# Reordering the last mixer step of a conv + S5 decoder layer: the last gate projection behind the last state outputs, the last taps and gate products behind the last states

## The chip, the cores and the metric

The kernel runs on one Trainium2 chip with all 8 cores. The batch is split over the cores (one of the 8 prompts and 16 of the 128 decode sequences each); weights are read whole by every core, and the cores exchange nothing. The metric is the device time in microseconds (us) of the slowest core, median over runs.

## The reference

One layer with two parallel groups, then a SwiGLU block. Per core there are 2176 positions (2048 of a prompt, 8 x 16 of decoding), width 1024.

```
xn   = rmsnorm(x);  [B | C | xc | u] = xn @ w_in          # 512 columns each
conv : B * sum_k conv_w[k] * shift_k(C * xc)               # 3 taps
S5   : h_t = Lbar h_{t-1} + Bbar u_t ; z = gelu(Re(C h_t) + D u_t)
       ssm = z * sigmoid(z @ w_glu + b_glu)
x    = x + concat(conv, ssm) @ w_out
x    = x + (silu(rmsnorm(x) @ w_gate) * (rmsnorm(x) @ w_up)) @ w_down
y    = rmsnorm(x)          # also returned: last conv rows and last S5 states
```

## The kernel before

Each engine runs a program written out by hand in order; semaphores are the only link between engines. Positions are laid out as 8 phases of 272 columns (256 prompt blocks and 16 decode sequences), so that a state needs a scan over 256 blocks and everything within a block is a matmul. The stages on TensorE are: transposes of the normed input and the u projections; four mixer steps, one for each 128 channels; the GLU matmuls (`glu`, L393); the output projection (`w_out`, L404) with transposes of its normed result (L268); 22 x 5 gate and up tiles (L419); the down projection (L433).

The mixer steps are a software pipeline. For channel group j: `cx(j)` projects C and xc (L288), VectorE multiplies them into `VX` (`vx`). `taps(j, k)` adds two taps into `CA` (L831; ScalarE has put in the third). `bm(j)` projects B, five column chunks on PSUM banks 0 to 3, and waits for `taps(j, 0)` first; `mix(j, q)` (L821) multiplies chunk q with `CA` into `MIX[j]` and so frees the bank. `e_prompt(j)` (L310) puts the block inputs of the scan into banks 4 to 7. `scan_part(j, hk, part)` is the scan of half hk in five parts: 0 multiplies PSUM with cosine and sine (L845, L848), 1 adds (L851, L853), 2 scans (L860), 3 multiplies back (L865) while GpSimd makes the other product (`back`, L1087), 4 writes the states `Z` and the last state `ZPO` (L876, L879). `y_out(j)` (L375, L380) needs both halves; it forms eight outputs from u and `Z`, and ScalarE applies GELU (L593). `e_sample` (L326) is 256 small matmuls for the decode states, into banks 4 to 7, once the scan inputs of step 3 have been read; VectorE then makes `ZN` (L1002 to L1008).

In the last step (i = 3) there is no next group to prepare. TensorE runs `y_out(2)`, `bm(3)`, `e_sample`, `y_out(3)`, `glu`. VectorE puts `taps(3)` between part 3 and part 4 of the first scan half, and the five `mix(3, q)` between the parts of the second.

GpSimd issues the weight loads in order. After its last product (`back(3, 1)`) it issues `WGLU` (4 loads, L1154), then waits for `e_sample` (whose table's memory `WOUT` takes) and issues `WOUT` (8 loads, L1157), then waits for the end of `y_out(3)` and issues the first `WGU`. `w_out(0)` waits for all of `WOUT` (`e.wait_ge(*LDWO(7))`), while `glu` needs only `WGLU`. The sync queue (SP) is in order too: it loads tiles 2 and 3 of `X` after part 3 of the last scan half; waits for `mix(3, 4)`; stores the conv rows (`convo`), `zpo` and `zno`; and loads `G2B` and tiles 4 to 7 of `X`, which take the memory of `VX` and `CA`.

Of the kernel before, what the change touches and what calls it, by code (L numbers as in the profile page):

```python
# [80 lines left out]
def program(counts, known):  # L81
# [22 lines left out]
    with ExitStack() as st, nc.allow_non_contiguous_dma(reason="small param layouts"):  # L104
# [148 lines left out]
        def tensor(e):  # L253
# [25 lines left out]
            def proj(ring, m, q, by, key):  # L279
                lo, hi = CH5[q]  # L280
                i = SLOT[m]
                b = next(ring)
                if q == 0:
                    e.wait_ge(*LDW[i](m))
                for w in BK.turn(b, ("pj", m, q), by, key):
                    e.wait_ge(*w)
                for k in range(8):
                    mm = e.matmul(PSUM[:, b, 0:hi - lo], lhsT=WIN[i][:, k, :], rhs=XT[:, k, lo:hi],  # L288
                                  start=(k == 0), stop=(k == 7))
                mm.then_inc(PJ.sem, PJ.up((m, q)))  # L290

            def cx(j, q):
                proj(four, 8 + j, q, XCA, (j, q))
                proj(four, 4 + j, q, VXV, (j, q))

            def bm(j):
                e.wait_ge(*TPV((j, 0)))
                for q in range(5):
                    proj(four, j, q, MXV, (j, q))
# [17 lines left out]
            def e_sample():  # L317
                for k in range(4):
                    for w in BK.turn(4 + k, ("es", k), ZNV, "last"):
                        e.wait_ge(*w)  # L320
                for j in range(4):
                    for ri in range(2):
                        col = (ri * 4 + j) * 16
                        for s in range(8):
                            for k in range(4):
                                mm = e.matmul(PSUM[:, 4 + k, col:col + 16],  # L326
                                              lhsT=BLT[32 * k:32 * k + 32, j, 7 - s, ri, :],
                                              rhs=UB[j][32 * k:32 * k + 32, s * NC_ + NCP:(s + 1) * NC_],
                                              start=(s == 0), stop=(s == 7), tile_position=(32 * k, 0),
                                              skip_group_check=True)  # L330
                mm.then_inc(ES.sem, ES.up("es"))
# [31 lines left out]
            def y_out(j, ring):  # L363
                z = ZR[j % 2]
                e.wait_ge(*LV(("p1", j, 1)))
                e.wait_ge(*ZHA(("h", j)))
                if j == 0:
                    e.wait_ge(*KTA("last"))
                    e.wait_ge(*CHP("last"))
                for s in range(8):  # L370
                    b = next(ring)
                    for w in BK.turn(b, ("y", j, s), GEL, (j, s)):
                        e.wait_ge(*w)
                    for tau in range(s + 1):
                        e.matmul(PSUM[:, b, 0:NC_], lhsT=KT[:, j, tau, :],  # L375
                                 rhs=UB[j][:, (s - tau) * NC_:(s - tau + 1) * NC_], start=(tau == 0), stop=False,
                                 skip_group_check=True)
                    for ri in range(2):
                        for k in range(4):
                            mm = e.matmul(PSUM[32 * k:32 * k + 32, b, 0:NC_], lhsT=CH[:, 4 * j + k, s, ri, :],  # L380
                                          rhs=z[:, ri, k, :], start=False, stop=(ri == 1),
                                          tile_position=(0, 32 * k), skip_group_check=True)
                    mm.then_inc(YP.sem, YP.up((j, s)))
# [68 lines left out]
            for i in range(4):  # L452
# [3 lines left out]
                if i < 3:  # L456
# [1 line left out]
                        cx(i + 1, q)  # L458
                    e_prompt(i + 1)
                    cx(i + 1, 4)  # L460
            bm(3)
            e_sample()
            y_out(3, four)
            e.wait_ge(*LDGLU(3))
            for q in range(5):
                glu(q)
# [269 lines left out]
        def vector(e):  # L736
# [63 lines left out]
            def turn(j):  # L800
                e.wait_ge(*TBA(("a", j, 3)))
                e.tensor_scalar(out=t3(COS[j % 2]), in0=t3(SIN[j % 2]), scalar1=MAGIC, scalar2=MAGIC, op0=ADD,
                                op1=SUB).then_inc(TBV.sem, TBV.up(("r", j)))

            def vx(j, q):
                lo, hi = CH5[q]
                b = BK.of["pj", 4 + j, q]
                e.wait_ge(*PJ((4 + j, q)))
                e.wait_ge(*XCA((j, q)))
                if j == 1 and q == 0:  # L810
                    e.wait_ge(*TR((0, 16, 1)))
                if j >= 2 and q == 0:
                    e.wait_ge(*HAL(("o", j - 2)))
                e.tensor_tensor(out=flat(VX[j % 2])[:, 2 * NC_ + lo:2 * NC_ + hi], in0=PSUM[:, b, 0:hi - lo],  # L814
                                in1=XC[(5 * j + q) % 2][:, 0:hi - lo], op=MUL).then_inc(VXV.sem, VXV.up((j, q)))

            def mix(j, q):
                lo, hi = CH5[q]
                b = BK.of["pj", j, q]
                e.wait_ge(*PJ((j, q)))  # L820
                e.tensor_tensor(out=MIX[j][:, lo:hi], in0=PSUM[:, b, 0:hi - lo], in1=caf[j][:, lo:hi],  # L821
                                op=MUL).then_inc(MXV.sem, MXV.up((j, q)))

            def taps(j, k):
                vf = flat(VX[j % 2])
                if k == 1:
                    e.wait_ge(*HAL(("c", j)))
                    e.wait_ge(*CAA(j))
                else:
                    e.wait_ge(*TPV((j, 1)))  # L830
                e.scalar_tensor_tensor(out=caf[j], in0=vf[:, k * NC_:k * NC_ + 8 * NC_],  # L831
                                       scalar=PARA[:, A_CW + 3 * j + k:A_CW + 3 * j + k + 1], in1=caf[j], op0=MUL,
                                       op1=ADD).then_inc(TPV.sem, TPV.up((j, k)))
# [114 lines left out]
            for i in range(4):  # L948
                scan_part(i, 0, 0)
                if i:  # L950
                    vx(i, 4)
                    mix(i - 1, 0)
                    mix(i - 1, 1)
                scan_part(i, 0, 1)
                if i:
                    mix(i - 1, 2)
                scan_part(i, 0, 2)
                if i:
                    mix(i - 1, 3)
                    mix(i - 1, 4)  # L960
                scan_part(i, 0, 3)
                if 0 < i < 3:
                    turn(i + 1)
                if i == 3:
                    taps(3, 1)
                    taps(3, 0)
                scan_part(i, 0, 4)
                scan_part(i, 1, 0)
                scan_part(i, 1, 1)
                if i < 3:  # L970
                    vx(i + 1, 0)
                else:
                    mix(3, 0)
                    mix(3, 1)
                scan_part(i, 1, 2)
                if i < 3:
                    vx(i + 1, 1)
                else:
                    mix(3, 2)
                    mix(3, 3)  # L980
                scan_part(i, 1, 3)
                if i < 3:
                    taps(i, 1)
                    vx(i + 1, 2)
                else:
                    mix(3, 4)
                scan_part(i, 1, 4)
                if i < 3:
                    taps(i, 0)
                    vx(i + 1, 3)  # L990

            es = PSUM[:, 4:8, 0:128].rearrange("p k (r j b) -> p r j k b", r=2, j=4)
            z4 = lambda ri: ZN[:, ri, :, :].rearrange("p (j k) b -> p j k b", j=4)
            l8 = lambda t: t[:, :, 8].unsqueeze(2).to_broadcast([128, 16, 16])
# [4 lines left out]
            for ri, (c0, c1, op) in enumerate(((L9R, L9I, SUB), (L9I, L9R, ADD))):  # L999
                if ri:  # L1000
                    e.wait_ge(*ZNV(("s", 0)))
                e.tensor_tensor(out=s_a, in0=H0[:, 0, :, :], in1=l8(c0), op=MUL).then_inc(ZNV.sem, ZNV.up(("a", ri)))  # L1002
                e.tensor_tensor(out=s_b, in0=H0[:, 1, :, :], in1=l8(c1), op=MUL).then_inc(ZNV.sem, ZNV.up(("b", ri)))
                e.wait_ge(*ZNV(("b", ri)))
                e.tensor_tensor(out=ZN[:, ri, :, :], in0=s_a, in1=s_b, op=op).then_inc(ZNV.sem, ZNV.up(("s", ri)))
                e.wait_ge(*ZNV(("s", ri)))
                for j in range(4):
                    e.tensor_tensor(out=z4(ri)[:, j], in0=z4(ri)[:, j], in1=es[:, ri, j], op=ADD).then_inc(  # L1008
                        ZNV.sem, ZNV.up("last" if (ri, j) == (1, 3) else (ri, j)))

            for q in range(5):
                lo, hi = CH5[q]
# [323 lines left out]
```

## Time and profile before

| | |
|---|---|
| median of 3 runs | 843.32 us (842.7 to 843.86) |
| the profiled execution, device time | 844.2 us |
| its span, slowest core (core 0) | 842.7 us |
| spans of cores 1 to 7 | 838.7, 842.1, 839.1, 837.8, 840.7, 840.4, 839.2 us |
| mean granted TensorE clock, cores 0 to 7 | 0.977 to 0.986 of full |
| core 0: TensorE busy | 760.4 us (90%) |
| core 0: VectorE, ScalarE, GpSimd busy | 374.7, 257.0, 114.7 us |
| core 0: idle of TensorE ahead of `w_out` (L404) | 7.6 us |

The span is counted on the slowest core from its first to its last instruction; the device time of the same execution is 1.5 us more. Busy shares are averages over stages that differ; the last mixer step, the GLU and the start of `w_out` lie at 222 to 292 us of the span.

### The profile page before, as it was taken

The numbers are of one execution on the slowest core, as the hardware profiler recorded it, in microseconds if no ns is written. First come the engines' busy times: TensorE is split into PE (matmuls) and PEld (weight loads), VectorE is DVE, ScalarE is ACT, GpSimd is POOL, SyncE is SP. The second block draws the span as 40 slices with busy tenths as digits, with TensorE's granted clock in tenths as the row PEclk, the third lists the DMA queues.
The fourth block names the chain that finished last, engine by engine and source line by source line (L and its number), as shares of the span: only waits on it lengthen the run. The fifth ranks groups of instructions, "written<-read, shape, count | busy, mean of one in ns | idle before, by whom it ended". The sixth has DMA issues, their size and how long they took to land.

```text
span 842.7 us, 13103 instructions; the slowest of 8 cores (837.8 to 842.7 us)
## 1 busy us (share of the span) xinstructions
PE 760.4 (90%) x4876; PEld 394.6 (47%) x4876; DVE 374.7 (44%) x524; ACT 257.0 (30%) x486; POOL 114.7 (14%) x113
## 2 busy tenths in 40 slices
PE   0279986999887999899999999999999999999996
PEld 0136543555443355455555555555555444444442
DVE  3995368999973488522222222222222213323232
ACT  5467642445316344411111111111111111111211
POOL 4640562313140000001010100001010000000000
PEclk9989998999989899999999999999999999999998
DMA  8840211102049386624232232423221042342221
GB/s 212 220 142 2 33 19 26 29 12 61 4 95 225 118 289 216 163 38 75 39 62 52 43 71 38 76 38 65 48 48 29 1 150 100 118 132 101 100 77 74
DMA packets 24253, 72.50 MB, mean 86 GB/s; under 512 B 2944, under 2 KB 3840, under 8 KB 24192
## 3 DMA queue, kind: packets, MB, share of 16 engines
q0 software_dynamic: 10368, 24.12, 17.3%
q1 hardware_dynamic: 13536, 47.38, 16.9%
q8 instruction: 41, 0.67, 0.3%
q10 hardware_dynamic: 288, 0.17, 0.1%
q14 instruction: 20, 0.16, 0.1%
HBM read 77.60 MB, written 18.17 MB: 114 GB/s over the span
## 4 chain that ended last, share of the span: by engine, by line
PE 78%; DVE 9%; issue 5%; DMA 4%; ACT 1%; POOL 1%; DVEq 0%; ACTq 0%; POOLq 0%
PE PSUM L419 39%; PE PSUM L433 19%; PE PSUM L288 8%; PE PSUM L404 7%; DMA WOUT<-wout 3%; DVE XN L782 1%; PE PSUM L268 1%; DVE S L860 1%; DMA PARA<-para 1%; PE PSUM L343 1%; PE PSUM L310 1%; DVE S L848 1%; DVE S L865 1%; DVE CA L831 1%; PE PSUM L375 1%
## 5 line engine op out<-in xcount | busy, mean ns | idle before, releaser
L419 PE MATMUL PSUM<-XT,WGU 128*128 128x436 bf16 (+1 forms) x1760 | 325.6, 348 | 2.4 <-ACT SIL L723 2.4
L419 PEld LDWEIGHTS PSUM<-XT,WGU 128*128 128x128 bf16 x1760 | 172.3, 98 | 154.8 <-issue 4.5
L1044 DVE TENSOR_TENSOR ACT<-PSUM,SIL 128x436 bf16<-128x436 f32 (+1 forms) x110 | 67.1, 611 | 254.7 <-PE PSUM L419 252.8
L433 PE MATMUL PSUM<-WD,ACT 128*128 128x512 bf16 x748 | 161.6, 379 | 1.0 <-DVE ACT L1044 1.0
L288 PE MATMUL PSUM<-XT,WIN 128*128 128x436 bf16 (+1 forms) x640 | 126.1, 357 | 14.9 <-DVE VX L814 7.6
L723 ACT ACTIVATE SIL<-PSUM 128x436 f32<-128x436 f32 (+1 forms) x110 | 58.6, 534 | 260.7 <-PE PSUM L419 260.7
L433 PEld LDWEIGHTS PSUM<-WD,ACT 128*128 128x128 bf16 x748 | 73.1, 98 | 89.5 <-issue 1.4
L288 PEld LDWEIGHTS PSUM<-XT,WIN 128*128 128x128 bf16 x640 | 62.7, 100 | 75.4 <-issue 25.9
L404 PE MATMUL PSUM<-WOUT,MIX 128*128 128x512 bf16 x272 | 63.9, 392 | 7.6 <-DMA WOUT<-wout 7.6
L268 PE MATMUL PSUM<-IDB,XN 128*128 128x128 bf16 x272 | 23.4, 239 | 42.3 <-DVE XN L782 41.6
L1054 DVE TENSOR_TENSOR X1R<-PSUM,X1R 128x512 f32<-128x512 f32 x34 | 23.5, 692 | 84.5 <-PE PSUM L433 84.5
L487 ACT ACTIVATE JNK<-X1R 128x1024 bf16<-128x1024 f32 x17 | 18.0, 1058 | 138.4 <-DVE X1R L1054 138.4
L1073 POOL DMA_DIRECT2D WGU<-wgu x22 | 11.7, 531 | 348.8 <-PE PSUM L419 260.2
L404 PEld LDWEIGHTS PSUM<-WOUT,MIX 128*128 128x128 bf16 x272 | 26.7, 100 | 38.9 <-issue 11.8
L268 PEld LDWEIGHTS PSUM<-IDB,XN 128*128 128x128 bf16 x272 | 19.4, 107 | 48.4 <-issue 44.4
L782 DVE SCALAR_TENSOR_TENSOR XN<-XR,RS,G1B 128x1024 bf16<-128x1024 f32 x17 | 34.4, 2073 | 1.2 <-DVE RS L772 1.1
L1026 DVE TENSOR_TENSOR X<-PSUM,X 128x512 f32<-128x512 f32 x34 | 23.4, 688 | 22.7 <-PE PSUM L404 22.7
L1087 POOL TENSOR_TENSOR S<-S,SIN 128x1024 f32<-128x1024 f32 x8 | 19.9, 2485 | 89.9 <-DVE S L860 89.9
L487 ACT ACTIVATE XN<-X 128x1024 bf16<-128x1024 f32 x17 | 18.0, 1058 | 43.3 <-DVE X L1026 41.4
L504 ACT CAST XT<-PSUM 128x512 bf16<-128x512 f32 x43 | 23.6, 603 | 13.1 <-PE PSUM L268 13.0
L375 PE MATMUL PSUM<-UB,KT 128*128 128x272 bf16 x144 | 22.8, 286 | 2.6 <-DVE ZPO L879 2.0
L1059 DVE SCALAR_TENSOR_TENSOR YO<-X1R,RS,G3B 128x1024 f32<-128x1024 f32 x17 | 21.8, 1285 | 2.7 <-DVE RS L772 2.4
(131 smaller groups left out, 546.5 us busy)
## 6 DMA issues: line engine op xcount, KB each, us to landing
WGU<-wgu POOLq DMA_DIRECT2D x22, 512.0 KB, 5.1
XR<-x SPq DMA_DIRECT2D x17, 512.0 KB, 5.7
X<-x SPq DMA_DIRECT2D x17, 512.0 KB, 5.3
x_s<-X SPq DMA_DIRECT2D x17, 512.0 KB, 3.5
X1R<-x_s SPq DMA_DIRECT2D x17, 512.0 KB, 4.3
y<-YO SPq DMA_DIRECT2D x17, 512.0 KB, 2.9
WD<-wd POOLq DMA_DIRECT2D x22, 256.0 KB, 5.9
WIN<-win POOLq DMA_DIRECT2D x16, 256.0 KB, 6.9
```

Of the source, the lines that this page charges most:

```text
L268: mm = e.matmul(PSUM[:, b, kk * 128:(kk + 1) * 128], lhsT=XN[i][:, k * 128:(k + 1) * 128], rhs=IDB[:, :], start=True, stop=True)
L288: mm = e.matmul(PSUM[:, b, 0:hi - lo], lhsT=WIN[i][:, k, :], rhs=XT[:, k, lo:hi], start=(k == 0), stop=(k == 7))
L375: e.matmul(PSUM[:, b, 0:NC_], lhsT=KT[:, j, tau, :], rhs=UB[j][:, (s - tau) * NC_:(s - tau + 1) * NC_], start=(tau == 0), stop=False, skip ...
L404: mm = e.matmul(PSUM[:, b, :], lhsT=MIX[k][:, t * 128:(t + 1) * 128], rhs=WOUT[k][:, half * 512:(half + 1) * 512], start=(k == 0), stop=(k ...
L419: mm = e.matmul(PSUM[:, b, 0:hi - lo], lhsT=WGU[f % 3][:, gi, k, :], rhs=XT[:, k, lo:hi], start=(k == 0), stop=(k == 7))
L433: mm = e.matmul(PSUM[:, b, :], lhsT=ACT_[f][:, t * 128:(t + 1) * 128], rhs=WD[f][:, half * 512:(half + 1) * 512], start=(f == 0), stop=(f ...
L487: e.activation(out=junk, in_=x, func=AF.Square, accum_out=SS[ci][:, t:t + 1]).then_inc(SQ.sem, SQ.up((ci, t)))
L504: e.copy(out=XT[:, hh * 4:hh * 4 + 4, t * 128:(t + 1) * 128], in_=PSUM[:, b, :].rearrange("p (k c) -> p k c", k=4)).then_inc(XTA.sem, XTA. ...
L723: e.activation(out=SIL[n % 2][:, 0:hi - lo], in_=PSUM[:, b, 0:hi - lo], func=AF.Silu).then_inc(SLA.sem, SLA.up((f, q)))
L782: e.scalar_tensor_tensor(out=XN[u % 4][:, :], in0=XR[u % 6][:, :], scalar=RS[0][:, u:u + 1], in1=G1B[:, :], op0=MUL, op1=MUL).then_inc(XNV ...
L1044: e.tensor_tensor(out=ACT_[f][:, lo:hi], in0=PSUM[:, b, 0:hi - lo], in1=SIL[(5 * f + q) % 2][:, 0:hi - lo], op=MUL).then_inc(ACV.sem, ACV. ...
L1054: e.tensor_tensor(out=xs, in0=PSUM[:, b, :], in1=xs, op=ADD).then_inc(Y1V.sem, Y1V.up((t, half)))
```

## The change

On TensorE `bm(3)` moves from ahead of `e_sample` to behind `y_out(3)`. On VectorE the two `taps(3)` and the five `mix(3, q)` move from among the scan parts of step 3 to behind the `ZN` work. Nothing is added or removed; the programs of ScalarE, GpSimd and SP stay as they are.

```diff
@@ tensor
-            bm(3)
             e_sample()
             y_out(3, four)
+            bm(3)
             e.wait_ge(*LDGLU(3))
             for q in range(5):
                 glu(q)
@@ vector
                 scan_part(i, 0, 3)
                 if 0 < i < 3:
                     turn(i + 1)
-                if i == 3:
-                    taps(3, 1)
-                    taps(3, 0)
                 scan_part(i, 0, 4)
                 scan_part(i, 1, 0)
                 scan_part(i, 1, 1)
                 if i < 3:
                     vx(i + 1, 0)
-                else:
-                    mix(3, 0)
-                    mix(3, 1)
                 scan_part(i, 1, 2)
                 if i < 3:
                     vx(i + 1, 1)
-                else:
-                    mix(3, 2)
-                    mix(3, 3)
                 scan_part(i, 1, 3)
                 if i < 3:
                     taps(i, 1)
                     vx(i + 1, 2)
-                else:
-                    mix(3, 4)
                 scan_part(i, 1, 4)
...
                     e.tensor_tensor(out=z4(ri)[:, j], in0=z4(ri)[:, j], in1=es[:, ri, j], op=ADD).then_inc(
                         ZNV.sem, ZNV.up("last" if (ri, j) == (1, 3) else (ri, j)))
+            taps(3, 1)
+            taps(3, 0)
+            for q in range(5):
+                mix(3, q)
```

On TensorE, between the end of `y_out(2)` (its last rows carry `Z_85` and `UB_54`) and `e_sample` (`BLT`), the program has this piece of difference:

```order
 L375 MATMUL PSUM<-UB_54,KT 128x272 x8
 L380 MATMUL PSUM<-Z_85,CH 32x272 x8
-L288 MATMUL PSUM<-XT,WIN_102 128x436 x32
-L288 MATMUL PSUM<-XT,WIN_102 128x432 x8
 L326 MATMUL PSUM<-UB_52,BLT 128x16 x64
 L326 MATMUL PSUM<-UB_53,BLT 128x16 x64
```

The 40 matmuls of `bm(3)` no longer stand ahead of `e_sample`. On the same engine at the end of `y_out(3)` (`Z_86`, `UB_55`), ahead of the GLU:

```order
 L375 MATMUL PSUM<-UB_55,KT 128x272 x8
 L380 MATMUL PSUM<-Z_86,CH 32x272 x8
+L288 MATMUL PSUM<-XT,WIN_102 128x436 x32
+L288 MATMUL PSUM<-XT,WIN_102 128x432 x8
 L393 MATMUL PSUM<-MIX_48,WGLU 128x436
```

They stand there now, and the GLU comes after them. On VectorE, from part 3 of the first scan half of step 3 on, the program before is (`CA_109` is `CA` of step 3, `MIX_47` is `MIX[3]`):

```order
L865 TENSOR_TENSOR S_96<-S_95,COS_92 128x1024
L831 SCALAR_TENSOR_TENSOR CA_109<-VX_66,PARA,CA_109 128x2176 x2
L876 TENSOR_TENSOR Z_86<-S_96,S_97 128x2x255
...
L853 TENSOR_TENSOR S_97<-S_95,S_96 128x512
L821 TENSOR_TENSOR MIX_47<-PSUM,CA_109 128x436 x2
L860 SCALAR_TENSOR_TENSOR S_95<-RR,S_97 128x256 x4
L821 TENSOR_TENSOR MIX_47<-PSUM,CA_109 128x436 x2
L865 TENSOR_TENSOR S_96<-S_95,COS_92 128x1024
L821 TENSOR_TENSOR MIX_47<-PSUM,CA_109 128x432
```

and from the end of part 1 of the second half on it is now:

```order
L853 TENSOR_TENSOR S_97<-S_95,S_96 128x512
L860 SCALAR_TENSOR_TENSOR S_95<-RR,S_97 128x256 x4
L865 TENSOR_TENSOR S_96<-S_95,COS_92 128x1024
L876 TENSOR_TENSOR Z_86<-S_96,S_97 128x2x255
...
L996 TENSOR_TENSOR ZN<-ZN,PSUM 128x64 x4
L831 SCALAR_TENSOR_TENSOR CA_109<-VX_66,PARA,CA_109 128x2176 x2
L821 TENSOR_TENSOR MIX_47<-PSUM,CA_109 128x436 x4
L821 TENSOR_TENSOR MIX_47<-PSUM,CA_109 128x432
```

Seven instructions that stood ahead of the last `ZPO` stand behind the last `ZN`.

## Rows read from the trace of the kernel before

**Rows 1.** Timeline, TensorE, core 0: start us, us, engine, line, operation, count [idle before]

```profile
228.85 0.42 PE L380 MATMUL PSUM<-Z,CH 128*32 128x272 bf16 x8
230.33 7.51 PE L288 MATMUL PSUM<-XT,WIN 128*128 128x436 bf16 x40 [1.07 <-DVE CA L831]
237.78 2.07 PE L326 MATMUL PSUM<-UB,BLT 32*128 32x16 bf16 x235
241.87 0.32 PE L326 MATMUL PSUM<-UB,BLT 32*128 32x16 bf16 x21 [2.02 <-issue]
244.16 0.39 PE L375 MATMUL PSUM<-UB,KT 128*128 128x272 bf16 x1 [1.97 <-DVE ZPO L879]
...
253.28 14.88 PE L393 MATMUL PSUM<-MIX,WGLU 128*128 128x436 bf16 x80
275.73 7.58 PE L404 MATMUL PSUM<-WOUT,MIX 128*128 128x512 bf16 x21 [7.57 <-DMA WOUT<-wout]
...
292.43 0.61 PE L268 MATMUL PSUM<-IDB,XN 128*128 128x128 bf16 x8
```

**Rows 2.** Chain of work that ended last, the piece ahead of `w_out`: start, us

```profile
246.59 28.79 DMA WOUT<-wout
```

**Rows 3.** Timeline, GpSimd, core 0

```profile
240.80 2.19 POOL L1154 DMA_DIRECT2D WGLU<-wglu x4
242.95 4.27 POOL L1157 DMA_DIRECT2D WOUT<-wout x8
```

**Rows 4.** Stretches, TensorE: us, busy (count), granted clock, DMA share, GB/s

```profile
240.00:241.00 1.00, 0.00 (x0) 0.82 0.00 0
247.00:248.00 1.00, 1.00 (x13) 0.77 0.75 140
281.00:282.00 1.00, 1.00 (x5) 0.70 0.00 0
244.00:276.00 32.00, 24.28 (x181) 0.87 1.01 220
```

**Rows 5.** Timeline, VectorE, core 0

```profile
224.91 5.06 DVE L831 SCALAR_TENSOR_TENSOR CA<-VX,PARA,CA 128x2176 f32<-128x2176 f32 x2
...
233.68 0.69 DVE L851 TENSOR_TENSOR S<-S,S 128x512 f32<-128x512 f32 x1
...
234.90 1.12 DVE L821 TENSOR_TENSOR MIX<-PSUM,CA 128x436 bf16<-128x436 f32 x2
...
238.28 1.10 DVE L821 TENSOR_TENSOR MIX<-PSUM,CA 128x436 bf16<-128x436 f32 x2
...
241.86 0.59 DVE L821 TENSOR_TENSOR MIX<-PSUM,CA 128x432 bf16<-128x432 f32 x1
...
243.64 0.15 DVE L879 TENSOR_TENSOR ZPO<-S,S 128x2 f32<-128x2 f32 x1
...
247.28 0.62 DVE L1008 TENSOR_TENSOR ZN<-ZN,PSUM 128x64 f32<-128x64 f32 x4
```

**Rows 6.** Timeline, TensorE, core 4

```profile
243.11 0.39 PE L375 MATMUL PSUM<-UB,KT 128*128 128x272 bf16 x1 [0.22 <-issue]
...
253.58 14.88 PE L393 MATMUL PSUM<-MIX,WGLU 128*128 128x436 bf16 x80
...
289.23 0.61 PE L268 MATMUL PSUM<-IDB,XN 128*128 128x128 bf16 x8
```

**Rows 7.** DMA, 195 to 345 us: queue packets, MB, engines' share; issue, KB each, us to landing

```profile
q1 hardware_dynamic: 5334, 18.20, 35.5%
q0 software_dynamic: 2304, 4.46, 19.4%
...
G2B<-g SPq DMA_DIRECT2D x1, 512.0 KB, 13.0
```

**Rows 8.** Timeline, SP queue, core 0

```profile
243.02 0.67 SPq L1212 DMA_DIRECT2D convo<-OSC  x1
...
248.36 0.58 SPq L1219 DMA_DIRECT2D G2B<-g  x1
```

## The prediction on record

> **What bounds the kernel now.** I first read the page: TensorE is busy for 90% of the span, and only short stretches of idle can be won back. One of the larger ones stands ahead of `w_out`: 7.6 us. I then read TensorE's timeline over the last mixer step [rows 1]. In order: `y_out(2)` ends at 229.3; `bm(3)` starts at 230.33, after 1.07 us of waiting for the taps; `e_sample` takes from 237.78 to 242.2, with 2.02 us of "issue" in it; `y_out(3)` starts at 244.16, when the last `ZPO` is written; the GLU runs from 253.28 to 268.16; then TensorE waits 7.57 us for `WOUT`. So this stretch has two ends that race: the chain VectorE scan, `y_out(3)`, GLU, and the load of `WOUT`. The load ends last. The chain view says the same: 28.79 us of DMA lie ahead of `w_out` [rows 2], and behind them there is nothing but GpSimd's issue of `WGLU` from 240.80 and `WOUT` from 242.95 [rows 3]. That issue starts when `back(3, 1)` is done, which itself waits for VectorE's last scan (L860). What counts for the time is thus how early VectorE ends that scan, then whether the GLU or the load is done later.
>
> The stretches [rows 4] give two more facts. From 244 to 276 the 16 DMA engines are full (share 1.01), so `WOUT` waits behind other traffic. And TensorE's granted clock falls to half (1.2 GHz) during the thin `e_sample` and the idle behind it (0.82 on average in 240 to 241, so the fall is at about 240.6), and is back in 247 to 248 (0.77, so at about 247.5): the first 3.3 us of `y_out(3)` ran at 1.2 GHz. After the 7.57 us of idle it is 1.2 GHz from the first `w_out` matmul at 275.73 until about 281.6 (0.70 in 281 to 282). The first 64 matmuls of `w_out` therefore took 292.43 - 275.73 = 16.7 us; without the 5.9 us at half clock they would take 16.7 - 2.95 = 13.8 us.
>
> **VectorE.** Removed from ahead of the last `ZPO` are the taps (4.98 us from their start to the next instruction, of the 5.06 shown), and `mix` at 1.12, 1.10 and 0.59, which to the next start is 1.04, 1.02 and 0.52 [rows 5]: 7.56 us. Four instructions now follow directly the one whose result they read. Such a step costs about 0.1 to 0.15 us more, as at 233.68, which starts 0.1 after its input is written. I take 0.65 for them and a gain of 6.9. The last `ZPO` ends at 243.79 - 6.9 = 236.9, `ZN` at 247.90 - 6.9 = 241.0. The taps then run to 246.0, and `mix(3, q)` follow as `bm(3)` delivers.
>
> The last scan part moves by the taps and two `mix` only, less 0.2: 4.98 + 1.04 - 0.2 = 5.8 us. GpSimd's `WGLU` issue so goes from 240.80 to 235.0 and that of `WOUT` from 242.95 to 237.2. `WOUT` also needs `e_sample`, below; that is no limit.
>
> **TensorE.** `e_sample` follows `y_out(2)` at 229.3. Its banks 6 and 7 must have been read by part 0 of the second half, done ahead of 233.68, less 5.0: 228.7. It takes 4.4 us and ends at 233.7, 3.6 us ahead of the next need. `y_out(3)` starts with the last `ZPO`: 244.16 - 6.9 = 237.3. Its clock will have fallen again, as the same thin work and a longer idle lie ahead. On core 0 it took 253.28 - 244.16 = 9.1 us; on core 4 253.58 - 243.11 = 10.5 [rows 6]. These are the bounds; without any half clock it would be 9.1 - 1.65 = 7.5. I take 9.8, as the idle ahead is longer than it was on core 0. So `y_out(3)` ends at 247.1. `bm(3)` needs the taps: 246.0 and the 0.4 us that TensorE took to react before, 246.4. The cover is 0.7 us; with a faster `y_out(3)` the taps would set the start, so `bm(3)` can't start ahead of 246.4 on this core. Its fifth chunk needs the bank of its first, free once `mix(3, 0)` is done at about 249.2; it starts at 253.1. `bm(3)` takes its 7.5 us, the GLU starts at 254.6. So the reorder alone makes the GLU 1.3 us later: 6.9 us won ahead of `y_out(3)`, 7.5 of projection put behind it, and 0.7 from the clock. The third GLU tile takes the bank of the last `bm(3)` chunk, freed by one `mix` of 0.6 us, while two GLU tiles (1.5 us) run: hidden. The GLU ends at 254.6 + 14.9 = 269.5.
>
> **WOUT.** What must be moved ahead of its landing: in 150 us queue 0 held the engines for 19.4% with 4.46 MB, 6.5 us per MB written; queue 1 for 35.5% with 18.2 MB, 2.9 us per MB [rows 7]. `WOUT` is 2.1 MB (8 of 256 KB): 13.7 us; `WGLU` 3.4; tiles 2 and 3 of `X` 3.1: 20.2 us. Transfers started about 3 us after the first issue, so 238 + 20.2 = 258. The rest of what shared the 32 us before (tiles 4 to 7 of `X`, `G2B`, `zno`) is now behind `mix(3, 4)`, at 255, and the first `WGU` comes after `WOUT` in its queue. The late bound leaves the traffic as it was and shifts the landing with the issue: 275.38 - 5.8 = 269.6. The early bound is 258, the late one equals the GLU's end. I take the load as hidden, as both ends are at or ahead of 269.5.
>
> In SBUF: State Buffer, section "SBUF: two separate sides", the Trainium skill warns that a DMA issued from GpSimd can stand still while VectorE runs an instruction that takes both ports, about 3100 ns for one of 620. By that rule twelve issues would last to about 272, and `WOUT` would not be earlier. The row disagrees: eight `WOUT` issues took 4.27 us beside the same state and `ZN` instructions that will lie beside them now [rows 3, 5], 0.53 us each. The taps begin at 241.0, when the issues are nearly over; two full taps of delay would put `WOUT` at 263, still hidden.
>
> **SP.** `mix(3, 4)` now ends at about 255.2 instead of 242.4, and SP's queue waits on it: `convo` goes from 243.02 to 255.3, `G2B` from 248.36 to about 257, tiles 4 to 7 after it. `G2B` took 13.0 us on full engines [rows 7, 8]; at worst it lands at 270, and VectorE needs it with the first `w_out` result at 271. TensorE would wait only later still, as eight banks hold four tiles. Cost nothing.
>
> **The sum.** `w_out` starts at 269.5 at full clock, and the 64 matmuls end at 269.5 + 13.8 = 283.3 against 292.43: 9.1 us less (6.2 from the start, 2.9 from the clock). All behind it keeps its pace. Core 4 reached that point at 289.23 and gains less, but was 4.9 us shorter overall; core 0 should remain the slowest. As eight cores each draw their clock phase in `y_out(3)` and the slowest counts, I take 0.4 off: -8.7 us. That is 844.2 - 8.7 = 835.5 for the profiled execution; the median of the runs is 0.9 below that execution, so 843.32 - 8.7 = 834.6.
>
> **Rivals.**
> 1. `WOUT` still ends last. Full engines before speak for it, and that the other cores load in the same moments; against it that 3 MB of other traffic goes behind. Landing at 271 to 273 with a short wait, perhaps a half clock for some us: 275.73 - 272 = 3.7, and half of the 2.9: -5, 838.3.
> 2. `e_sample` suffers. Its 256 small matmuls had 2.02 us of issue gap after the roomy `bm(3)`; now they follow the dense `y_out(2)`. If the gaps grow beyond the slack of 3.6 us, `y_out(3)` moves; at 2 us more than the slack: -6.7, 836.6.
> 3. Slower: SP's queue behind `mix(3, 4)`. If `G2B` or tile 4 of `X` lands so late that VectorE can't start on `w_out`'s results, TensorE stops, with full banks. It could stand `G2B` until about 277 for nothing; the gain is gone when it lands at 286, 29 us after issue. Only the last `WOUT` tile, behind full engines, took so long (28.8). With 5 us more: 845 to 848.
> 4. No change: the issue of `WOUT` is held back in a way that takes the 5.8 us again (the page's rule above would do that, and the GLU is 1.3 later but hidden in the same wait): 843.
>
> **How the numbers follow.** Forecast 0.70 (own range 833.2 to 836.2), rival 1 0.12, rival 2 0.11, rival 3 0.03, rival 4 0.04. The low end is the taps' limit: `bm(3)` at 246.4 instead of 247.1 and no allowance gives -9.8, 833.5, with 0.4 for the spread of the runs: 833.1. The high end takes in rival 2 and the near part of rival 1: 837.6. Faster by over 0.2% (1.7 us, about what these measurements can tell from nothing) has forecast and rivals 1 and 2: 0.93; same 0.04; slower 0.03.
>
> **What would show it.** The last `ZPO` at about 237; GpSimd's `WOUT` issue at 237; `bm(3)` behind `y_out(3)` with at most a short wait for `CA`; GLU start near 254.6; no wait for `WOUT` and a clock of 1.0 through the start of `w_out`; first transposes of the second norm near 283. Wrong would be a wait for `WOUT` or for `X` and `G2B` on VectorE, or gaps in `e_sample` that reach beyond 237.

## The result: 6.7 us faster, and the wait for WOUT gone

The changed kernel takes 836.63 us (median of 4 runs, 836.28 to 836.82) against 843.32 for the kernel before (842.7 to 843.86): ratio 0.9921, interval 0.9901 to 0.9940. The profiled execution took 836.82 us (844.2 before, so -7.4). Forecast were 834.6 for the median, 835.5 for the profiled execution, and a range of 833.1 to 837.6. Of each kernel's executions the text uses those in which no die was disturbed.

| core | 0 | 1 | 2 | 3 | 4 | 5 | 6 | 7 |
|---|---|---|---|---|---|---|---|---|
| span before, us | 842.7 | 838.7 | 842.1 | 839.1 | 837.8 | 840.7 | 840.4 | 839.2 |
| span after, us | 833.6 | 831.6 | 834.3 | 833.5 | 833.4 | 835.0 | 833.6 | 833.2 |

TensorE after, core 5, now the slowest (timeline, columns as in [rows 1]; line numbers of VectorE, GpSimd and SP behind the edit have moved by a few):

```profile
229.10 0.42 PE L380 MATMUL PSUM<-Z,CH 128*32 128x272 bf16 x8
229.45 1.36 PE L326 MATMUL PSUM<-UB,BLT 32*128 32x16 bf16 x150
233.22 0.99 PE L326 MATMUL PSUM<-UB,BLT 32*128 32x16 bf16 x106 [2.41 <-issue]
238.53 0.39 PE L375 MATMUL PSUM<-UB,KT 128*128 128x272 bf16 x1 [4.33 <-DVE ZPO L879]
...
248.81 7.53 PE L288 MATMUL PSUM<-XT,WIN 128*128 128x436 bf16 x40
256.18 14.87 PE L393 MATMUL PSUM<-MIX,WGLU 128*128 128x436 bf16 x80
270.88 13.98 PE L404 MATMUL PSUM<-WOUT,MIX 128*128 128x512 bf16 x64
284.70 0.61 PE L268 MATMUL PSUM<-IDB,XN 128*128 128x128 bf16 x8
```

Between the GLU and `w_out` there is no wait, and 64 matmuls of `w_out` take 13.8 us. The GLU starts later than before (256.18 here, 254.51 on core 0, against 253.28), as forecast. The same places on core 0, the slowest before:

```profile
237.57 0.39 PE L375 MATMUL PSUM<-UB,KT 128*128 128x272 bf16 x1 [4.26 <-DVE ZPO L879]
247.14 7.53 PE L288 MATMUL PSUM<-XT,WIN 128*128 128x436 bf16 x40
254.51 14.87 PE L393 MATMUL PSUM<-MIX,WGLU 128*128 128x436 bf16 x80
...
283.03 0.61 PE L268 MATMUL PSUM<-IDB,XN 128*128 128x128 bf16 x8
```

VectorE and GpSimd after, core 5, around the last scan half ([rows 3, 5]):

```profile
233.21 1.23 DVE L865 TENSOR_TENSOR S<-S,COS 128x1024 f32<-128x1024 f32 x1
236.74 0.69 DVE L876 TENSOR_TENSOR Z<-S,S 128x510 bf16<-128x510 f32 x1 [2.30 <-POOL S L1080]
...
242.54 5.07 DVE L831 SCALAR_TENSOR_TENSOR CA<-VX,PARA,CA 128x2176 f32<-128x2176 f32 x2
```

```profile
233.25 3.38 POOL L1080 TENSOR_TENSOR S<-S,SIN 128x1024 f32<-128x1024 f32 x1 [9.11 <-DVE S L860]
236.58 2.18 POOL L1147 DMA_DIRECT2D WGLU<-wglu  x4
238.73 4.26 POOL L1150 DMA_DIRECT2D WOUT<-wout  x8
```

A wait that was not forecast stands here: VectorE idles 2.30 us for GpSimd's product, which took 3.38 us. SP's queue went as forecast, to 257 us and later (the answer to [rows 8]):

```profile
257.18 0.34 SPq L1205 DMA_DIRECT2D convo<-OSC  x1
...
258.73 0.43 SPq L1212 DMA_DIRECT2D G2B<-g  x1
```

The landing times of `WOUT` (least, median, longest, from issue), and the stretch in which the clock comes back, against [rows 2] and [rows 4]:

```profile
DMA to landing us min/median/max: 10.9/14.9/18.6
```

```profile
244.00:245.00 1.00, 1.00 (x12) 0.74 1.17 145
```

Both are of core 5. `WOUT`'s last tile, issued at 242.4, was there by 261.0, 10 us ahead of need. TensorE's granted clock had gone to half in 234 to 235 us, as `e_sample` ended, and came back at about 244.5, so that `y_out(3)` ran 6 of its 10.3 us at 1.2 GHz.

### The profile page after: what moved, and what is told of

It is laid out like the page before. It is cut to its first block, busy times and chain, and to the rows that moved or that the text cites. A ratio compares the mean times of both kernels' runs of the same rounds, so it can differ in the third digit from the quotient of the medians.

```text
span 835.0 us, 13103 instructions; the slowest of 8 cores (831.6 to 835.0 us)
## 1 busy us (share of the span) xinstructions
PE 759.0 (91%) x4876; PEld 394.5 (47%) x4876; DVE 374.2 (45%) x524; ACT 256.8 (31%) x486; POOL 115.7 (14%) x113
## 4 chain that ended last, share of the span: by engine, by line
PE 82%; DVE 9%; issue 5%; ACT 1%; DMA 1%; POOL 1%; DVEq 0%; ACTq 0%; POOLq 0%
PE PSUM L419 39%; PE PSUM L433 19%; PE PSUM L288 9%; PE PSUM L404 7%; PE PSUM L393 2%; DVE XN L782 2%; PE PSUM L268 1%; PE PSUM L375 1%; DVE S L860 1%; DMA PARA<-para 1%; PE PSUM L343 1%; POOL S L1080 1%; PE PSUM L380 1%; DVE Z L876 1%; PE PSUM L310 1%
## 5 line engine op out<-in xcount | busy, mean ns | idle before, releaser
L268 PE MATMUL PSUM<-IDB,XN 128*128 128x128 bf16 x272 | 23.6, 239 | 42.3 <-DVE XN L782 41.6
L404 PE MATMUL PSUM<-WOUT,MIX 128*128 128x512 bf16 x272 | 61.0, 379 | 0.0
L268 PEld LDWEIGHTS PSUM<-IDB,XN 128*128 128x128 bf16 x272 | 19.4, 107 | 48.5 <-issue 44.4
```

The lines of the kernel that those rows point to most:

```text
L268: mm = e.matmul(PSUM[:, b, kk * 128:(kk + 1) * 128], lhsT=XN[i][:, k * 128:(k + 1) * 128], rhs=IDB[:, :], start=True, stop=True)
L404: mm = e.matmul(PSUM[:, b, :], lhsT=MIX[k][:, t * 128:(t + 1) * 128], rhs=WOUT[k][:, half * 512:(half + 1) * 512], start=(k == 0), stop=(k ...
```

## Experiments

Each was timed beside the kernel before; the ratio is to that kernel.

**The load traffic alone, without the reorder.** The kernel before, with

```diff
@@ sync, kernel before
             e.dma_start(out=zn_o, ...)
+            e.wait_ge(*GL((1, 3)))
             e.dma_start(out=G2B[:, :], ...)
             for t in range(4, 8):
                 load_x2(t)
```

> The kernel before, with one edit: SP issues G2B and tiles 4 to 7 of X only when the GLU matmuls of the second chunk are done (about 259 us) instead of at 248. Nothing else moves, GpSimd issues WOUT at 242.95 as before. Theory: WOUT was late as much for the traffic beside it as for its issue. G2B and the four tiles held the engines for 2.6 MB x 2.9 = 7.7 us out of the 32 that ended at 275.4; without them WOUT lands at about 268, the wait of 7.6 us nearly goes, and the half clock behind it with it: 7 to 10 us less than before, 834 to 836. Rival: WOUT's landing goes by its issue alone (its own queue is the limit): no change, 843. Second rival: the loads are then late for w_out, and VectorE waits for G2B ahead of its first X: part of the gain is lost, 838.

Measured: 834.0 to 838.4 us, ratio 0.9916 (0.9888 to 0.9943). GpSimd's issues stand where they stood before (242.91), and yet, on core 3, the slowest:

```profile
242.91 4.26 POOL L1157 DMA_DIRECT2D WOUT<-wout  x8
```

```profile
253.95 14.88 PE L393 MATMUL PSUM<-MIX,WGLU 128*128 128x436 bf16 x80
268.84 13.97 PE L404 MATMUL PSUM<-WOUT,MIX 128*128 128x512 bf16 x64
```

The longest landing fell from 28.8 to 22.0 us and the wait was gone, though only just: that tile landed at 268.5, and the GLU ended at 268.8. One semaphore wait on SP gives on the slowest core what the whole reorder gives. On the cores in the middle it gives more: the mean of the fourth and fifth of the eight spans is 839.8 us before, 833.6 after the change, and 831.5 here. It was repeated:

> The kernel before with only SP's loads of G2B and tiles 4 to 7 of X held back until the second GLU chunk, once more with more rounds. It had 834.0 to 838.4 us; on its slowest core the GLU started at 253.95, two us ahead of the changed kernel's slowest. Theory: the moved load traffic is the whole gain of the change, and the reorder of TensorE and VectorE adds nothing: equal to the changed kernel or up to 2 us less, 834.5 to 837. Rival: the reorder contributes, through the earlier issue of WOUT: 838 or more, as WOUT's landing at about 266 to 269 leaves some executions a wait.

Measured: 836.4 to 837.9, ratio 0.9935 (0.9906 to 0.9964). On the slowest core, core 5, a part of the wait was back, since `e_sample` ended late and held the issue until 246.1:

```profile
246.12 4.24 POOL L1157 DMA_DIRECT2D WOUT<-wout  x8 [1.90 <-PE PSUM L326]
```

```profile
272.22 13.97 PE L404 MATMUL PSUM<-WOUT,MIX 128*128 128x512 bf16 x64 [1.87 <-DMA WOUT<-wout]
```

Four other cores idled 0.3 to 1.1 us at the same place, each until 0.3 to 0.6 us after its last `WOUT` tile had landed. The three times lie on both sides of the 837 up to which the theory reached, and below the 838 of the rival. The intervals of this kernel and the changed one overlap, so that the traffic is the whole gain is not refuted; what the reorder adds is slack in `WOUT`, which this kernel lacks. The opposite experiment, `WOUT` issued 5.8 us earlier with SP's loads left at 248 us, was not run. The late bound of the prediction's sum, 269.6, says that it could have hidden the load as well, so that these runs show the moved traffic to be enough, and not that the earlier issue is worth nothing.

**The slack of WOUT in the changed kernel.**

```diff
@@ gpsimd, changed kernel
-            e.wait_ge(*ES("es"))
+            e.wait_ge(*YP((3, 7)))
             for k in range(8):
                 e.dma_start(out=WOUT[k][:, :], ...)
```

> The changed kernel, but GpSimd issues WOUT only after y_out(3), at about 249.2 instead of 238.7; all else is the same. Theory: WOUT, landed at 261, has 10 us of slack to the GLU's end at 271. Issued 10.5 us later, beside the loads that SP issues from 258 on, it lands at 272 to 276: a wait of 1 to 5 us comes back, with the half clock behind the longer ones: 838 to 844. Rival: the queue drains faster with nothing ahead of it, WOUT lands by 271, and nothing changes: 836.6.

Measured: 836.1 and 837.0, ratio 0.9929 (0.9887 to 0.9972), as the changed kernel. On core 0, issued from 248.91, the last tile took 16.0 us and was there at 268.5, 2.1 us ahead of need; no core waits. My expectation of 272 or later was wrong. The middle tile took 10.1 us from issue to landing, against 14.8 on core 0 of the changed kernel, where `WGLU` (up to 10.5 us to landing) and two tiles of `X` had been issued just ahead of it; that this company is the reason is argued, not shown. So in the changed kernel an issue 10 us later costs nothing, while in the kernel before the company of `G2B` and four tiles of `X` was worth 7 us of landing.

```profile
248.91 4.23 POOL L1150 DMA_DIRECT2D WOUT<-wout  x8 [10.46 <-PE PSUM L380]
...
253.06 0.61 POOL L1066 DMA_DIRECT2D WGU<-wgu  x1
```

**The chain that sets the time now.** In the changed kernel only the taps go back:

```diff
                 scan_part(i, 0, 3)
...
+                if i == 3:
+                    taps(3, 1)
+                    taps(3, 0)
                 scan_part(i, 0, 4)
...
-            taps(3, 1)
-            taps(3, 0)
             for q in range(5):
                 mix(3, q)
```

> The changed kernel, but with the two taps(3) back behind part 3 of the first scan half; mix(3) and bm(3) stay late. Theory: the chain of VectorE's scan, y_out(3), bm(3) and GLU sets the time now, and WOUT has some 10 us of slack. The taps put 5.0 us into that chain, so y_out(3), the GLU and the end come 5 us later; WOUT is issued 5 us later too and stays hidden: 841 to 842, w_out still at full clock and with no wait. Rival: WOUT is near its limit, and a wait for it comes back: over 843.

Measured: 840.3 to 843.6, median 841.6, ratio 0.9983 (0.9969 to 0.9997). Five us of VectorE ahead of the states are five us of the kernel (core 6):

```profile
243.88 0.39 PE L375 MATMUL PSUM<-UB,KT 128*128 128x272 bf16 x1 [4.58 <-DVE ZPO L879]
253.63 7.53 PE L288 MATMUL PSUM<-XT,WIN 128*128 128x436 bf16 x40
261.00 14.87 PE L393 MATMUL PSUM<-MIX,WGLU 128*128 128x436 bf16 x80
275.70 13.98 PE L404 MATMUL PSUM<-WOUT,MIX 128*128 128x512 bf16 x64
```

**The two products of the last scan part.**

```diff
@@ scan_part, part 3, behind the product with cb
+                    if (j, hk) == (3, 1):
+                        e.tensor_tensor(out=f4(S3), in0=f4(S1), in1=sn, op=MUL)...
@@ part 4 and SP wait for this product of VectorE's instead of GpSimd's
...
@@ gpsimd
-                back(i, 1)
+                if i < 3:
+                    back(i, 1)
```

> The changed kernel, but the second product of the last scan half (part 3, S times sine) is done by VectorE right behind the first instead of by GpSimd beside it. In the trace after, on core 5, GpSimd's product took 3.38 us where it took 2.35 before, because VectorE's own product (1.23 us) started 0.04 us ahead of it, and VectorE then waited 2.30 us. Theory: the two can't run together; one after the other on VectorE they take 2 x 1.13 us, so the states start 3.38 + 0.15 - 2.4 = 1.1 us earlier, and the end too: 835.5 against 836.6. The issue of WGLU and WOUT no longer waits for GpSimd's product. Rival: VectorE is slower on its own product than 1.2 us or the half clock of y_out(3) takes the gain: within 0.3 us of the changed kernel.

Measured: 835.4 to 836.2, median 835.8, ratio 0.9912 (0.9898 to 0.9927). The trace shows the size (core 5):

```profile
234.14 1.23 DVE L865 TENSOR_TENSOR S<-S,COS 128x1024 f32<-128x1024 f32 x1
235.28 1.22 DVE L867 TENSOR_TENSOR S<-S,SIN 128x1024 f32<-128x1024 f32 x1
236.60 0.69 DVE L881 TENSOR_TENSOR Z<-S,S 128x510 bf16<-128x510 f32 x1
```

From the first product to the states it is 2.46 us, against 3.53 in the changed kernel (233.21 to 236.74): 1.07 us, as expected. In the time the intervals overlap; 0.8 us less than 836.6 fits but is not proven by itself.

**bm(3) split over the idle.**

```diff
@@ tensor, changed kernel (each mix(3, q) waits for the taps itself)
             e_sample()
-            y_out(3, four)
-            bm(3)
+            for q in range(2):
+                proj(four, 3, q, MXV, (3, q))
+            y_out(3, cycle((2, 3)))
+            for q, b in ((2, 2), (3, 3), (4, 0)):
+                proj(cycle((b,)), 3, q, MXV, (3, q))
```

> The changed kernel, but bm(3) is split: chunks 0 and 1 (banks 0 and 1) stand between e_sample and y_out(3), without a wait for the taps; y_out(3) goes round banks 2 and 3 only; chunks 2 to 4 follow it; each mix(3) waits for the taps itself. Theory: TensorE's idle of 4.3 us ahead of y_out(3) is work missing, and bm(3) behind y_out(3) is on the chain. 3.0 us of bm(3) go into the idle, and the clock is back at 2.4 GHz for part of y_out(3) earlier (half clock cost about 2.5 us there): 3 to 5 us less than the changed kernel, 831.5 to 833.5. Rival: with two banks y_out(3) waits for each GELU (0.40 us plus reaction) and loses 0.3 us for each of 6 steps: only 1 to 2 us less. Rival: WOUT (landed at about 261 us) ends last again: it can't, as the GLU would end at 266 at the earliest.

Measured: 832.4 to 833.7, median 832.6, ratio 0.9877 (0.9861 to 0.9893). The two chunks took 5.6 us, at half clock, and `y_out(3)` then 7.8 us (239.76 to 247.56) on core 4 where it takes 9.4 to 10.3 in the changed kernel; it took 7.8 on all eight cores. The two-bank rival is refuted: no wait for a GELU in it.

```profile
234.33 5.59 PE L288 MATMUL PSUM<-XT,WIN 128*128 128x436 bf16 x16
...
247.56 4.58 PE L288 MATMUL PSUM<-XT,WIN 128*128 128x436 bf16 x24
```

**Is the slow y_out(3) the clock?** The changed kernel with useless matmuls between `e_sample` and `y_out(3)` (22 of 436 columns, into bank 0), and the changed kernel itself beside it:

> The changed kernel, with 22 matmuls of 436 columns put between e_sample and y_out(3), whose result nobody reads (bank 0). They add work and take none away; at 2.4 GHz they would take 4.1 us, at 1.2 GHz 8. Theory: the clock is already down when e_sample ends (0.64 in 234 to 235 us, 0.50 after), so the fill runs slow at first, 5 to 7.5 us in all, and can end up to 3 us after the states are ready; y_out(3) then runs at full clock in 7.8 us (as in the run with bm(3) split) instead of 9.6 to 10.3. Both nearly cancel: between -0.5 and +1.5 us against the changed kernel. Rival: the clock goes by something other than TensorE's own work, and y_out(3) still takes about 10 us: 2 to 3 us slower.

> The changed kernel itself once more, as the measure for the three kernels beside it: 836.6 again, 0.8% below the kernel before. On the slowest core y_out(3) takes 9.5 to 10.3 us, the GLU starts at 254.5 to 256.2, and no wait stands ahead of w_out.

Measured: with fill 835.3 to 837.2, ratio 0.9901 (0.9865 to 0.9936); the changed kernel 836.8 to 837.5, ratio 0.9907 (0.9886 to 0.9927). 5.6 to 6.7 us of added work cost nothing: the fill ended after the states were ready, and `y_out(3)` then took 7.8 to 8.3 us on the eight cores, against 9.4 to 10.2 in the changed kernel beside it. On core 1 the clock was 0.60 in 238 to 239 us and 1.00 from 239 on; the states were ready at 239.2, the fill ended 1.7 us later:

```profile
235.21 5.89 PE L466 MATMUL PSUM<-XT,WIN 128*128 128x436 bf16 x22
240.94 0.28 PE L375 MATMUL PSUM<-UB,KT 128*128 128x272 bf16 x1
```

So the slow `y_out(3)` is the clock, and the clock goes by what TensorE itself did before.

**Chunks inside e_sample.** The kernel with `bm(3)` split, and in `e_sample` (the real edit hands the places over as an argument):

```diff
                 for j in range(4):
+                    if j in (1, 3):     # bm(3) chunk 0, chunk 1
+                        proj(four, 3, (1, 3).index(j), MXV, ...)
                     for ri in range(2):
```

> The kernel with bm(3) split, but its chunks 0 and 1 stand inside e_sample, ahead of its second and its fourth quarter. Theory: the gap of 2.4 us in e_sample is TensorE's instruction supply running dry under many short matmuls, and the fall of the clock follows from it; with a chunk of 16 long ones every 64 or 128 short ones the supply keeps up, the clock stays at 2.4 GHz, and the two chunks take 3.0 us instead of 5.6. e_sample and chunks end at about 235.5, y_out(3) starts with the states at 238.4 instead of 239.8: 1 to 1.5 us less than with the plain split, 831.8 to 832.3. Rival: the gap stays, being a matter of place in the program, and the clock falls all the same: y_out(3) again in 10 us, 1 us more than the plain split.

Measured: 834.1 to 834.7, ratio 0.9874 (0.9850 to 0.9899): no better than the plain split. The supply gap did shrink, from 2.4 to 0.4 to 1.0 us over the cores, and both chunks ran at full clock. But TensorE was then done early, waited 2.73 us on the slowest core, core 3, the clock fell in that wait, and `y_out(3)` took 10.3 us (238.91 to 249.24):

```profile
238.91 0.39 PE L377 MATMUL PSUM<-UB,KT 128*128 128x272 bf16 x1 [2.73 <-DVE ZPO L884]
```

On core 0 it waited longer and the clock did not fall; `y_out(3)` took 7.8 us (236.32 to 244.11):

```profile
236.32 0.28 PE L377 MATMUL PSUM<-UB,KT 128*128 128x272 bf16 x1 [2.93 <-DVE ZPO L884]
238.00:239.00 1.00, 1.00 (x17) 1.00 1.00 363
```

Core 1 did the same behind 2.80 us of idle. So the length of the idle alone does not decide; what does is open. The theory had the first half right; the rival named the outcome on the slowest core.

**All three edits, then with a short fill.**

> The interleaved kernel, with VectorE making both products of the last scan half, and with y_out(3) waiting for the states only ahead of its first matmul that reads them. Theory: the states are ready 1.1 us earlier (237.1 to 237.3), and y_out(3) follows them; GLU at about 249.5: 1 us less than the interleaved kernel alone, 830.8 to 831.3. Rival: the chunks in e_sample set the start, and nothing is won. WOUT must land by about 264; issued behind e_sample's end it does at about 259.

Measured: 831.0 to 832.7, median 832.4, ratio 0.9847 (0.9824 to 0.9869). The clock stayed at 1.00 through `y_out(3)` on five cores and fell to half for 3.4 us on three, the slowest among them.

> The kernel with all three edits (chunks inside e_sample, both products on VectorE, late wait for the states), and 8 matmuls of 436 columns whose result nobody reads between e_sample and y_out(3). In the kernel without them the clock still fell, at about 239.4, behind the idle of 1.2 to 2 us. Theory: 1.5 us of fill keep TensorE at work until the states are ready, the clock stays at 2.4 GHz, y_out(3) takes 7.8 to 8.2 us on all cores instead of 9: 1 us less, 831.4. Rival: the fill ends behind the states and costs what it wins: 832.4 as without it.

Measured: 830.15, 830.31 and 832.02, ratio 0.9862 (0.9832 to 0.9891). The clock stays at 1.00 on all eight cores, and on core 6, the slowest, `y_out(3)` with its first matmul at 238.87 ends at 246.67, 7.8 us:

```profile
236.55 0.91 PE L470 MATMUL PSUM<-XT,WIN 128*128 128x436 bf16 x4
238.14 0.90 PE L470 MATMUL PSUM<-XT,WIN 128*128 128x436 bf16 x4 [0.68 <-issue]
238.87 0.28 PE L378 MATMUL PSUM<-UB,KT 128*128 128x272 bf16 x1
```

```profile
236.00:238.00 2.00, 1.46 (x69) 1.00 0.00 0
238.00:240.00 2.00, 1.86 (x23) 1.00 0.09 14
```

Both beat the changed kernel by 4 to 6 us. What the fill itself adds to the three edits is seen in the clock; in the time it is not shown, as the lower times come with a ratio that is no lower, and the two intervals overlap.

## Why the prediction was right, and where it was off

- **What bounds the stretch: right.** `WOUT` ended last before; afterwards the GLU does. The taps experiment shows the scan chain as the setter now, and the late issue of `WOUT` shows that the load has at least 10 us to give.
- **WOUT's landing: right.** The early bound of the sum gave 258, measured were 260.1 on core 0 and 261.0 on core 5. The sum left open how much of this is the earlier issue and how much the moved traffic. The traffic alone is enough for the gain (834 to 838 us without any reorder); what the issue alone would give no run shows.
- **The Trainium skill's rule on DMA issue: the row decided rightly.** Eight `WOUT` issues took 4.26 us after, as 4.27 before; the rival "no change" that hung on it did not occur. The prediction read the rule too widely. In SBUF: State Buffer, section "SBUF: two separate sides", the Trainium skill states it for a VectorE instruction in a mode that takes both ports. In section "Who interferes with whom" the Trainium skill says that `tensor_tensor` has no such mode. The state and `ZN` instructions are of that kind, and the 4.26 us agree.
- **The states at 6.9 us earlier: mis-sized by about 1 us.** The sum took the last two products at their old length. Before, GpSimd's product began 0.8 us ahead of VectorE's and took 2.35 us. With no `mix` between, VectorE starts 0.04 us ahead, takes 1.23, and GpSimd's takes 3.38. From the end of `y_out(2)` to the start of `y_out(3)` it is 9.1 us on core 0 instead of the 8.0 forecast. Core 0 hit the forecast (283.03 against 283.3) only by luck: its earlier stages ran 0.7 us ahead in that execution, and `y_out(3)` and `bm(3)` took 0.4 us less than the sum had. Here the Trainium skill bears on the row: in SBUF: State Buffer, section "Who interferes with whom", it has it that a VectorE instruction with two SBUF inputs and a GpSimd one that reads SBUF exclude each other, the later one blocked. The rows agree in kind: 3.38 is 2.35 plus 1.03, nearly the whole of VectorE's 1.23.
- **y_out(3) at 9.8 us: right** (9.57 on core 0, 10.28 on core 5). Without any half clock it takes 7.8, not the 7.5 of the sum. `bm(3)` 7.4 to 7.5: right.
- **"All behind it keeps its pace": wrong, a term that the sum put at nothing.** At the first transposes of the second norm (L268) core 5 had won 7.4 us (292.09 before, 284.70 after), but its span only 5.7. The other 1.7 us were lost 60 us later, in the first gate tiles. TensorE idles 2.4 us ahead of them in both kernels; on core 5 the clock stayed at 1.00 behind this idle before, and was at half for 3.4 us after. Core 5 before, then core 5 after:

```profile
353.08 317.81 PE L419 MATMUL PSUM<-XT,WGU 128*128 128x436 bf16 x1728 [2.45 <-ACT SIL L723]
355.00:356.00 1.00, 1.00 (x7) 1.00 1.12 209
```

```profile
345.69 319.50 PE L419 MATMUL PSUM<-XT,WGU 128*128 128x436 bf16 x1728 [2.44 <-ACT SIL L723]
348.00:349.00 1.00, 1.00 (x4) 0.50 1.11 207
```

Before, cores 0, 2 and 6 paid this and five did not; after, all eight did, and so did all eight in the profiled executions of the changed kernel timed again and of the late issue, against 3 and 2 of eight in the two runs of the load traffic alone. The cause is open. The prediction's own rows held the sign: of the 4.9 us by which core 4 was shorter than core 0, it had only 3.2 at L268 (289.23 against 292.43). Without this, core 5 would have ended at 833.3 and core 2, at 834.3, would have been the slowest: 0.7 of the 1.3 us by which the profiled execution missed its 835.5.
- **The allowance of 0.4 us for the slowest core: mis-sized.** Core 0 gained 9.1 us in span, just the sum before the allowance. At L268 the other cores had won 6.2 to 8.8 us, where core 0 had won 9.4; most had stood idle less ahead of `w_out` (5.7 to 8.0 us against 7.57). A gain read from the slowest core was here the most that any core gained; the sum should have been made for each core, and the greatest time taken.
- **The 0.9 us between profiled execution and median: not borne out.** Of the 2.0 us between 834.6 and the measured 836.63, 0.7 lie here: after the change the median is only 0.2 below the profiled execution.
- **The range held with help from the rivals.** The forecast's own part of it, 833.2 to 836.2, was missed by 0.4 us. The number of rival 2, 836.6, is the one measured, by luck: its mechanism did not occur, as `e_sample` ended 4.3 us ahead of `y_out(3)`.
- **SP's queue, GLU banks: right**, at no cost: `G2B`, issued at 258.7, took 9.3 us to land, and VectorE did not wait for it. The gaps in `e_sample` grew from 2.0 to 2.5 us on core 0, and a little on core 6, within the slack. On the six others they fell, from 3.2 to 3.8 us in two gaps before to 2.1 to 2.5 in one; on five of these `y_out(3)` had started right behind the late `e_sample` before (core 4 in [rows 6], with 0.22 us of "issue"), so that there the end of `e_sample` had set the start and not the scan.

## What to carry to other kernels

When a load ends last, look at what shares its engines before moving its issue: here one wait on a queue of loads that nobody needed yet did on the slowest core the work of a reorder of two engines. When the slowest core is the one with the longest wait, work the sum out for the next cores too, since one of them will set the time. Compare the stages behind the changed stretch as well, core by core: here 1.7 us were lost 60 us later, in a stage that the change does not touch. And work moved behind a wait leaves an idle in which TensorE's clock can be at half, as it was here on all cores; parts of the moved work that need no result of the wait can be left in front of it.

## What the runs showed of the hardware

- Two products on VectorE and GpSimd, both from SBUF: 2.64 and 2.35 us with GpSimd first, 1.23 and 3.38 with VectorE first, 0.04 us apart. Both on VectorE: 1.14 us from start to start.
- 256 matmuls of 16 columns had one gap of 2.1 to 2.5 us over the cores, after 150, when the dense `y_out(2)` stood ahead. When `bm(3)` did, they had 2.0 to 3.8 us in one gap or two, the last after 235. With 8 long matmuls ahead of the second and the fourth quarter it was 0.4 to 1.0.
- TensorE's clock on core 5: half from 234.3 us, as the thin `e_sample` ended, through an idle of 4.3 us, until 244.5; full throughout on all eight cores with 8 matmuls of fill in a shorter idle. With chunks in `e_sample` it fell on core 3 in an idle of 2.73 us and stayed full on cores 0 and 1 through 2.93 and 2.80. `y_out(3)` cost 7.8 us at full clock and up to 10.5 otherwise.
